# Last expert's rows normalized apart and written by index; gate/up of experts 0 to 3 and of the last one taken slot by slot

### What does this kernel compute?

```python
# h: (512, 1024); w_gate_up: (32, 1024, 2048), gate and up columns interleaved; w_down: (32, 1024, 1024)
top_vals, top_idx = lax.top_k(logits, 4)
gates = softmax(top_vals)
def expert_block(xb, e):
    gu = xb @ w_gate_up[e] + b_gate_up[e]
    gate = minimum(gu[:, 0::2], 7.0)
    up = clip(gu[:, 1::2], -7.0, 7.0)
    act = gate * sigmoid(1.702 * gate) * (up + 1.0)
    return act @ w_down[e] + b_down[e]
# each token's four results, weighted by its gates, are summed and added to x
x = x + moe
return x * rsqrt(mean(x * x, -1) + 1e-5) * final_norm_g
```

### What does the change do?

Two things are changed. First, gate/up of experts 0 to 3 and of the last one is taken piece by piece (`gate_up_by_part`): for each slot both halves of the columns and the groups of 32 rows are multiplied, and then the slot is given back. All other experts keep the two passes; the transposes of the next expert's rows are issued in two halves for all. Second, where no expert has more than 128 rows, the last expert's result is no longer added to `acc_rows`. When the expert before it has been scattered, SyncE reads `acc_rows` back, and all four tiles are normalized and stored without the last expert's part, after the last expert's activation has been turned; the sums of the last expert's own rows are gathered by index, its result is added to them, they are normalized apart and written over their rows of the output by an indirect DMA, after the four stores.

```diff
--- before
+++ after
...
+BY_PART = (0, 1, 2, 3, NE - 1)
...
+        last_squares = big[:, 3072:4096]
+        end_acc = part(ring[:, 2, :], NT, D)
+        end_rows = part(ring[:, 3, :], NT, D)
...
+            ov = out[0].rearrange("(t p) d -> p t d", p=P)
             with sp.If(over):
                 with sp.Fori(NE, n_items) as i:
                     e = sp.value_load(item_e[0:1, bass.ds(i, 1)], min_val=0, max_val=NE - 1)
                     sp.wait_ge(down_free, i * 2)
                     for j in range(PARTS):
                         load_part(e, j, j)
+                for t in range(NT):
+                    sp.wait_ge(fin_ready, t + 1)
+                    sp.dma_start(ov[:, t, :], rows[:, t, :]).then_inc(stored, 16)
             with sp.Else():
-                sp.nop()
-
-            ov = out[0].rearrange("(t p) d -> p t d", p=P)
-            for t in range(NT):
-                sp.wait_ge(fin_ready, t + 1)
-                sp.dma_start(ov[:, t, :], rows[:, t, :]).then_inc(stored, 16)
+                sp.wait_ge(down_free, 2 * (NE - 1))
+                sp.wait_ge(scattered, 16 * (NE - 1))
+                for t in range(NT):
+                    sp.dma_start(end_acc[:, t, :], acc_rows[t * P:(t + 1) * P, :]).then_inc(x_in[t], 16)
+                for t in range(NT):
+                    sp.wait_ge(fin_ready, t + 1)
+                    sp.dma_start(ov[:, t, :], end_rows[:, t, :]).then_inc(stored, 16)
             sp.wait_ge(stored, 16 * NT)
...
+            def gather_sums(slots):
+                pool.indirect_dma_start(out=xg[0:BLK], out_offset=None, in_=acc_rows,
+                                        in_offset=bass.IndirectOffsetOnAxis(ap=slots[0:BLK, 0:1], axis=0),
+                                        bounds_check=SEQ - 1, oob_is_err=False).then_inc(last_in, 16)
+
+            def write_rows(slots):
+                pool.indirect_dma_start(out=out[0], out_offset=bass.IndirectOffsetOnAxis(ap=slots[0:BLK, 0:1], axis=0),
+                                        in_=ysb[0:BLK], in_offset=None, bounds_check=SEQ - 1, oob_is_err=False
+                                        ).then_inc(last_out, 16)
...
-            for i in range(NE):
+            for i in range(NE - 1):
...
             with pool.Else():
-                pool.nop()
-            pool.wait_ge(scattered, n_items * 16)
-            pool.wait_ge(gathered, n_items * 16)
+                pool.wait_ge(gathered, NE * 16)
+                pool.wait_ge(paused, 2 * NE)
+                pool.wait_ge(xt_done, NE)
+                pool.wait_ge(scattered, (NE - 1) * 16)
+                pause(0)
+                gather_sums(idx[(NE - 1) % 4])
+                pool.wait_ge(last_in, 16)
+                pool.wait_ge(paused, 2 * NE + 1)
+                pool.wait_ge(last_ready, 2)
+                pool.wait_ge(stored, 16 * NT)
+                pause(1)
+                write_rows(idx[(NE - 1) % 4])
+                pool.wait_ge(last_out, 16)
...
+                chained, roots = chain[0], root_count[0]
+                nc.scalar.preload_act_table_set("natural_log_exp_and_others")
+                act.wait_ge(scattered, n_items * 16)
+                for t in range(NT):
+                    act.dma_start(xres[:, t, :], acc_rows[t * P:(t + 1) * P, :]).then_inc(x_in[t], 16)
+                for t in range(NT):
+                    act.wait_ge(x_in[t], 32)
+                    nc.scalar.activation(rows[:, t, :], xres[:, t, :], ACT.Square, accum_out=ssq[:, t:t + 1]
+                                         ).then_inc(ssf, 1)
+                    root(t, 1)
             with act.Else():
-                act.nop()
-
-
-            nc.scalar.preload_act_table_set("natural_log_exp_and_others")
-            act.wait_ge(scattered, n_items * 16)
-            for t in range(NT):
-                act.dma_start(xres[:, t, :], acc_rows[t * P:(t + 1) * P, :]).then_inc(x_in[t], 16)
-            for t in range(NT):
-                act.wait_ge(x_in[t], 32)
-                nc.scalar.activation(rows[:, t, :], xres[:, t, :], ACT.Square, accum_out=ssq[:, t:t + 1]).then_inc(ssf, 1)
-                root(t, 1)
+                chain[0], root_count[0] = chained, roots
+                nc.scalar.preload_act_table_set("natural_log_exp_and_others")
+                act.wait_ge(turned, 2 * NE)
+                for t in range(NT):
+                    act.wait_ge(x_in[t], 32)
+                    nc.scalar.activation(end_rows[:, t, :], end_acc[:, t, :], ACT.Square, accum_out=ssq[:, t:t + 1]
+                                         ).then_inc(ssf, 1)
+                    if t > 0:
+                        root(t - 1, 1)
+                root(NT - 1, 1)
+                read_out(NE - 1, more)
+                for half in range(2):
+                    c = slice(half * 512, half * 512 + 512)
+                    act.wait_ge(last_sum, half + 1)
+                    nc.scalar.activation(last_squares[:, c], ysb[:, c], ACT.Square, accum_out=ssq[:, NT + half:NT + half + 1]
+                                         ).then_inc(last_sq, 1)
+                root(NT, 1)
+                act.wait_ge(last_gained, 1)
+                act.wait_ge(last_rinv, 1)
+                nc.scalar.activation(ysb[:, 0:512], xg[:, 0:512], ACT.Copy, scale=rstd[:, NT:NT + 1]).then_inc(last_ready, 1)
...
             with dve.Else():
-                dve.nop()
-
-            for t in range(NT):
-                dve.wait_ge(ssf, t + 1)
-                rms(t, 1, D)
+                chain[0] = chained
+
+                def mean_square(t):
+                    dve.wait_ge(ssf, t + 1)
+                    nc.vector.tensor_scalar(msq[:, t:t + 1], ssq[:, t:t + 1], 1.0 / D, EPS, ALU.mult, ALU.add
+                                            ).then_inc(msq_ready, 1)
+
                 dve.wait_ge(fing_in, 16)
-                nc.vector.scalar_tensor_tensor(out=rows[:, t, :], in0=xres[:, t, :], scalar=rstd[:, t:t + 1], in1=fing,
-                                               op0=ALU.mult, op1=ALU.mult).then_inc(fin_ready, 1)
+                mean_square(0)
+                for t in range(NT):
+                    if t + 1 < NT:
+                        mean_square(t + 1)
+                    dve.wait_ge(root_ready, norms + t + 1)
+                    link(nc.vector.reciprocal(rstd[:, t:t + 1], rstd[:, t:t + 1]))
+                    nc.vector.scalar_tensor_tensor(out=end_rows[:, t, :], in0=end_acc[:, t, :], scalar=rstd[:, t:t + 1],
+                                                   in1=fing, op0=ALU.mult, op1=ALU.mult).then_inc(fin_ready, 1)
+                read_out(NE - 1, more)
+                dve.wait_ge(last_in, 16)
+                dve.wait_ge(y0_ready, NE)
+                dve.wait_ge(y1_ready, NE)
+                for half in range(2):
+                    c = slice(half * 512, half * 512 + 512)
+                    nc.vector.tensor_tensor(ysb[:, c], ysb[:, c], xg[:, c], ALU.add).then_inc(last_sum, 1)
+                for half in range(2):
+                    c = slice(half * 512, half * 512 + 512)
+                    dve.wait_ge(last_sum, 2)
+                    nc.vector.tensor_tensor(xg[:, c], ysb[:, c], fing[:, c], ALU.mult).then_inc(last_gained, 1)
+                dve.wait_ge(last_sq, 2)
+                link(nc.vector.tensor_tensor(ssq[:, NT:NT + 1], ssq[:, NT:NT + 1], ssq[:, NT + 1:NT + 2], ALU.add))
+                nc.vector.tensor_scalar(msq[:, NT:NT + 1], ssq[:, NT:NT + 1], 1.0 / D, EPS, ALU.mult, ALU.add
+                                        ).then_inc(msq_ready, 1)
+                dve.wait_ge(root_ready, norms + NT + 1)
+                nc.vector.reciprocal(rstd[:, NT:NT + 1], rstd[:, NT:NT + 1]).then_inc(last_rinv, 1)
+                dve.wait_ge(last_gained, 2)
+                dve.wait_ge(last_rinv, 1)
+                nc.vector.tensor_scalar(ysb[:, 512:D], xg[:, 512:D], rstd[:, NT:NT + 1], None, ALU.mult
+                                        ).then_inc(last_ready, 1)
...
+            def pair_part(i, p, x, j):
+                w = gu_tile(slot_of(i, j))
+                for r in range(2):
+                    for h in range(2):
+                        q = 2 * p + h
+                        last = nc.tensor.matmul(sc_bank[p][h * PAIR:(h + 1) * PAIR, :], x[:, 2 * j + r, 0:PAIR],
+                                                w[:, r, q * 512:(q + 1) * 512], start=False, stop=(j == 3 and r == 1))
+                    if p == 0 and r == 0 and j > 0:
+                        last.then_inc(gu_free, 1)
+                    if p == 1 and r == 0 and j == 3:
+                        last.then_inc(quad_gu_done, 1)
+                return last
+
...
-            def quad_gu(i, f, x):
-                if f == 0:
+            def quad_gu(i, f, x, ks=range(KD)):
+                if f == 0 and 0 in ks:
                     await_y(i)
-                for q in range(4):
-                    nc.tensor.matmul(quad_bank[f][q * QUAD:(q + 1) * QUAD, :], onehot_of(i, QUAD),
```

(147 more changed lines are left out.)

### What does the profiler show before the change?

The page is one execution under the profiler, slowest core; times in us unless marked ns, Lnnn a source line. Parts: engine busy times, 40 slices in busy tenths (PEclk is TensorE's granted clock), DMA queues, the critical chain, the costliest instruction groups (busy, mean ns, idle before and its releaser), DMA issues.

```text
span 1436.2 us, 18998 instructions
## 1 busy us (share of the span) xinstructions
PE 1311.2 (91%) x6926; PEld 517.4 (36%) x6926; DVE 470.3 (33%) x1292; ACT 261.3 (18%) x598; POOL 135.9 (9%) x182
## 2 busy tenths in 40 slices
PE   7999997988799999979898979989898989998983
PEld 4445545555233333323232323333232323232321
DVE  2024446536532332313232322223231323232212
ACT  2034445331010111101010101011010101010102
POOL 1000000045010001000000101010100000010100
PEclk9999998999799999999999999999999999999997
DMA  8131111045799999999999999999999999999993
GB/s 294 58 118 59 59 59 59 1 157 231 262 414 384 400 394 393 407 396 403 396 402 401 395 396 392 406 395 406 401 394 400 391 390 404 402 395 399 394 368 130
DMA packets 57277, 452.67 MB, mean 315 GB/s; under 512 B 10089, under 2 KB 10089, under 8 KB 24145
## 3 DMA queue, kind: packets, MB, share of 16 engines
q1 hardware_dynamic: 47360, 424.88, 73.0%
q0 software_dynamic: 6176, 16.79, 4.9%
q10 hardware_dynamic: 3600, 9.07, 1.7%
HBM read 438.24 MB, written 16.79 MB: 317 GB/s over the span
## 4 chain that ended last, share of the span: by engine, by line
PE 69%; DMA 26%; DVE 2%; ACT 1%; issue 1%; SPq 0%; POOLq 0%; DVEq 0%; ACTq 0%
DMA ring<-in_w_gate_up_dram 24%; PE bank L1464 22%; PE bank L1511 9%; PE bank L1488 8%; PE bank L1264 8%; PE bank L1346 4%; PE bank L1261 4%; PE bank L1526 4%; PE bank L1424 2%; PE bank L1284 1%; PE bank L1321 1%; PE bank L1303 1%; PE bank L1454 1%; PE bank L1494 1%; DMA h_rows<-ring 1%
## 5 line engine op out<-in xcount | busy, mean ns | idle before, releaser
L1464 PE MATMUL bank<-ring,big 128*64 128x512 f32 x2048 | 484.0, 617 | 63.4 <-DMA ring<-in_w_gate_up_dram 60.7
L1464 PEld LDWEIGHTS bank<-ring,big 128*64 128x64 f32 x2048 | 144.8, 140 | 343.2 <-issue 250.8
L1511 PE MATMUL bank<-ring,big 128*64 128x512 f32 x1024 | 235.5, 597 | 0.0
L1124 DVE TENSOR_SCALAR big<-bank 128x256 f32<-128x256 f32 x64 | 27.2, 425 | 366.4 <-PE bank L1464 366.4
L1488 PE MATMUL bank<-ring,big 128*32 128x512 f32 x1024 | 118.7, 618 | 0.0
L1264 PE MATMUL bank<-ring 128*128 128x512 f32 x256 | 112.6, 597 | 0.0
L1511 PEld LDWEIGHTS bank<-ring,big 128*64 128x64 f32 x1024 | 68.7, 136 | 121.0 <-issue 114.2
L704 ACT ACTIVATE big<-big 128x256 f32<-128x256 f32 x64 | 26.7, 417 | 364.0 <-DVE big L1124 364.0
L462 POOL TENSOR_TENSOR pausing<-onesrow 1x1 f32<-1x1 f32 x65 | 12.8, 197 | 845.7 <-PE bank L1424 569.1
L1160 DVE TENSOR_SCALAR big<-bank,gate 64x512 f32<-64x512 f32 x32 | 24.1, 752 | 178.6 <-PE bank L1511 178.3
L712 ACT COPY big<-bank 128x256 f32<-128x256 f32 x64 | 24.2, 377 | 281.7 <-PE bank L1494 281.7
(11 more groups left out here) (198 smaller groups left out, 1081.1 us busy)
## 6 DMA issues: line engine op xcount, KB each, us to landing
ring<-in_w_gate_up_dram SPq DMA_DIRECT2D x128, 2048.0 KB, 27.0
ring<-in_w_down_dram SPq DMA_DIRECT2D x64, 2048.0 KB, 25.5
ring<-in_w_in_dram SPq DMA_DIRECT2D x6, 2048.0 KB, 14.4
ring<-in_w_out_dram SPq DMA_DIRECT2D x2, 2048.0 KB, 8.1
ring<-in_x_dram SPq DMA_DIRECT2D x4, 512.0 KB, 6.0
ring<-negc_rows ACTq DMA_DIRECT2D x1, 2048.0 KB, 7.3
h_rows<-ring ACTq DMA_DIRECT2D x4, 512.0 KB, 4.2
acc_rows<-ring ACTq DMA_DIRECT2D x4, 512.0 KB, 10.5
```

Source lines behind the costliest of these rows:

```text
L1464: last = nc.tensor.matmul(sc_bank[p][h * PAIR:(h + 1) * PAIR, :], x[:, k, 0:PAIR], w[:, k % 2, q * 512:(q + 1) * 512], start=False, stop=( ...
L1511: last = nc.tensor.matmul(down_bank[half * PAIR:(half + 1) * PAIR, :], actT[:, q // 2, jj, (q % 2) * PAIR:(q % 2 + 1) * PAIR], w[:, q % 2, ...
```

### What were the times without the change?

| what | value |
|---|---|
| time, median of 3 runs | 1436.86 us (1435.99 to 1437.5) |
| the profiled execution's own time | 1438.05 us |
| its span in the trace | 1436.2 us |
| TensorE busy | 1311.2 us (91%) |
| DMA queue of the weights | 424.88 MB, 73.0% of 16 engines' span |
| window 410 to 1400 us | DMA share 1.00, 397 GB/s, TensorE busy 924.94 of 990 us |
| window 1400 to 1420 us | DMA share 0.10 |
| TensorE waiting for gate/up pieces | 60.7 us in 24 waits |
| one matmul of 64 rows by 512 columns, line 1464 | 617 ns mean, pipelined |
| one sum of two 128x512 operands on VectorE, line 1024 | 686 ns |
| read-out of 64x512 on VectorE, line 1160 | 752 ns |
| load of ScalarE's table in the tail | 1.28 us |

### Faster or slower?

Run time stayed within half a per cent, down by 0.28%.

| | before | after |
|---|---|---|
| time, median of 18 runs each | 1436.72 us (1433.57 to 1439.08) | 1432.69 us (1431.17 to 1435.28) |
| ratio | 1 | 0.9972, 95% interval 0.9965 to 0.9978 |
| span of the profiled execution | 1436.2 us | 1430.3 us |

The change makes the kernel faster, by 4.0 us and not by 16.5 us; 1420 us was forecast, with a range of 1414 to 1427.

The account below looks back on a forecast made before the run. The prediction took the weight stream to bound the kernel from about 390 to 1395 us, then a serial tail of 41 us; 13 us (tail) + 3.5 us (early part) = 16.5 us gave 1420 us, range 1414 to 1427.

Parts of the forecast that it names:

- the tail: After the last gate/up piece: four tiles run beside the last down product, end near 1423 instead of 1436.2, gain 13 us.
- the early part: Experts 0 to 3: gate/up slots come back some 10 us sooner, closing DMA holes of 2.8 and 1.2 us; 3.5 us gained.
- four tiles of the norm done: In the tail: ScalarE begins the tiles about 1403, with a table load of 1.3 us, so they end near 1413.5.
- last rows read out, summed, normalized: In the tail, after the tiles: read-out 0.8 us, two additions 1.4, squares, root and scaling about 3.
- indexed write issued and landed: Last step forecast in the tail: an indexed write of about 4 us, with the end near 1423.
- from landing to the end: After the indexed write: no further step was forecast, 0 us.
- The last expert's order: Last expert's gate/up slot by slot: gate/up ends 5.3 us sooner, but the tiles hold back the read-out, eating the 5.3 us.
- The feared loss of 2 us in each of four experts: Strongest way to slower: exposed activation on busy TensorE, stream loses 8 us or more, about 1440 us; slower had chance 0.03.

### Why was the prediction right in its direction and wrong in its size?

The forecast was 1420 us, from 13 us in the tail and 3.5 us in the early weight stream. Measured were 1432.69 us, 4.0 us less than the 1436.72 of before. The main cause of the small gain is the drain with which GpSimd closes the program: 5.4 us that the change puts at the very end. The second is that the early part, the slots given back piece by piece in experts 0 to 3, gives nothing.

Step by step, on the clock of the profiled executions (span 1436.2 before, 1430.3 after):

| step | forecast | measured |
|---|---|---|
| stream earlier by closing its early holes | 3.5 us | 0 |
| four tiles of the norm done | 1413.5 | 1415.0 |
| last rows read out, summed, normalized | 5.2 us | 5.3 us, to 1420.3 |
| indexed write issued and landed | 4 us | 4.2 us, to 1424.5 |
| from landing to the end | 0 | 5.8 us, to 1430.3 |

The differences, 3.5, 1.5, 0.1, 0.2 and 5.8, add up to 11.1 us. The forecast end was 1423 less 3.5, or 1419.5, and the span ended 10.8 us later; the 0.3 between the two is rounding, as 1413.5, 5.2 and 4 make 1422.7.

**The end: a step was missing.** The prediction ended the kernel at the landing of the indexed write. But that write is GpSimd's, and GpSimd closes with a drain of 5381 ns, which began at 1424.7 when the write had landed. Before, the same drain (5303 ns) began at 1420.7 and was hidden by the last normalization, with the last store ending the kernel. Two runs show that it is the drain: in the kernel before, making GpSimd end after the stores and changing nothing else cost 5.2 us (ratio 1.0036, 1.0023 to 1.0049); in the changed kernel, a plain store by SyncE in place of the indexed write, which leaves out the writing by index and lets GpSimd be done with its drain at 1405.9, took 1427.65 us, 0.9932 of before instead of 0.9972, so 5.7 us less. Some 1.2 us of those are the shorter way of the write (3.0 us from the store's issue to SyncE's end, against 4.2).

**The early part: the step was wrong.** The prediction had the weight stream bound the kernel from about 390 us on, so that the DMA share of 0.44 in 385 to 390 and 0.88 in 450 to 460 was read as time lost. The slots did come back sooner and both holes did close, as forecast. But until past 560 us TensorE never waits for a weight in the trace before; it sets the pace there, and the DMA must idle somewhere until TensorE gives the next slots back. After the change idle time of that size stands in 470 to 480 (share 0.54, so 4.6 us, against 2.8 and 1.2). TensorE even lost time: it began expert 4 at 504.7 us instead of 501.2, and expert 2's first w_down slot came back 3.3 us later. That the w_down slots come back later was foreseen, but as a deduction of 0.5 us from a gain of 4.0, and for another reason: though the second pass no longer covers the activation, TensorE stood idle for only 0.55 us in 380 to 520, since it had the next expert's transposes and the first products of down to do meanwhile. The rest of the delay lies within its busy time: 64 products for groups of 32 rows, for one, took 7.27 us in four runs instead of 6.87 in one. With the early part alone the kernel was 0.15% slower (0.04 to 0.26%); with all of the change but the early part it took 0.9968 of before against 0.9972, the same. The feared loss of 2 us in each of four experts, 8 us in all and 1440 us, did not come about in the whole change.

**The tiles: the reload was left out, 1.5 us off.** It was right that the four tiles of the norm begin only after the last activation and a table load of 1.3 us, and that they hold back the last expert's read-out: its products were done at 1409.5 and read out from 1415.0 on. ScalarE was free at 1404.7. But the reload of 2 MB, which brings the tiles, was taken as landed by then. Issued at 1396 among the last weights, it took 10.6 us to its first tile against 3.1 before, and ScalarE waited 1.8 us for it. The tiles then took 8.5 us and not 9.5, which hides part of the miss. The last rows' steps came out within 0.2 us; the two additions took 1.3 us, where 1.4 had been taken from line 1024 of the kernel before, which is a product.

**The last expert's order: as forecast, worth little.** Giving the last expert's slots back piece by piece was forecast to end its gate/up sooner, by 5.3 us, and to lose that to the tiles. In the profile gate/up ended at 1398.1 instead of 1405.2, and the tiles began at 1406.5 instead of 1409.5 in a kernel with the new tail and all experts in two passes. That kernel took 0.9979 of before, against 0.9972: whether the order brings anything of the time is not resolved.

So what the change gained is its tail (0.9979 by itself, 3.0 us): it starts the reload 24.6 us sooner, at 1396 instead of 1420.6, and gives back 18.7 us: 7.5 for the reload among the weights (10.6 us to its first tile against 3.1), 5.4 at the closing (5.8 with the drain, where 0.4 followed the last store), and 5.8 for the last rows' own sums, norm and write, less a shorter norm of the tiles. Why the drain is that long, and whether the reload is slow by shared DMA engines or by its place behind the weights in SyncE's queue, stays open; neither was tried.

### What carries over to other kernels?

Ask of the engine that will be the last one at work what it does between its last instruction and the end: here GpSimd needs 5.3 us, SyncE 7 ns, so a last transfer by GpSimd costs its drain and one by SyncE doesn't. A low DMA share is lost time only where the consumer of the stream waits for it; look for the consumer's first wait, and count idle time before that as room. And price a reload that is moved forward into the weight stream by transfers inside the stream (10.6 us here), not by the same transfer when the DMA engines have nothing else to do (3.1 us).

### What did the runs show of the hardware?

GpSimd's closing drain was 5303 ns and 5299 ns where it came with all transfers landed, once 15.6 us after the last of them, and 5381 ns just behind an indexed write that had landed. Begun while GpSimd still issued that write it took 6641 ns, 1.3 us until the issue ended and again 5.4 us, with the write still to land. The closing drains of the others in the changed kernel were 7 ns (SyncE), 73 ns (TensorE), 501 ns (VectorE) and 734 ns (ScalarE). The last two began with the engine's last instruction, of 0.49 and 0.72 us, and ended with it, so nothing shows a cost of their own.

The reload of four times 512 KB took 3.1 us to its first tile after the weights had landed, from ScalarE's queue, and 10.6 us among the last weights, from SyncE's.
